# Allocating the gather rings after the shared work area in SBUF instead of ahead of it

## The diff under test

The declarations of dist, u_ring, v_ring, tile_io, gain_row and front move to other places in the same list; edge, a tensor of 24 floats that nothing reads or writes, is left out. No instruction, no size and no order of work is changed, only SBUF addresses. Before, the rings stand ahead of front, right behind hist, dist and edge; after it front stands behind the mixers' small tensors, and the rings behind front (26,118 floats).

```diff
         self.hist = sb("hist", [P, XCH, B_CONV - 1])
-        self.dist = sb("dist", [P, 2 * P])
-        self.edge = sb("edge", [P, 24])
-        self.u_ring = sb("u_ring", [P, RU, D])
-        self.v_ring = sb("v_ring", [P, RV, D])
-        self.tile_io = sb("tile_io", [P, 2, D])
-        self.gain_row = sb("gain_row", [P, D])
-        self.front = sb("front", [P, 26118])
         self.state = sb("state", [P, B_WIDTH])
...
         self.hm = sb("hm", [P, 52])
+        self.dist = sb("dist", [P, 2 * P])
         self.a_max = sb("a_max", [P, GT, A_HEADS])
...
         self.c_sum = sb("c_sum", [P, GT, C_HEADS])


+        self.front = sb("front", [P, 26118])
         cut = lambda at, n: self.front[:, at:at + n]
...
+        self.u_ring = sb("u_ring", [P, RU, D])
+        self.v_ring = sb("v_ring", [P, RV, D])
         self.z_early = self.v_ring[:, 4:4 + GT, :]
         self.z_late = cut(18432, 2048).rearrange("p (t n) -> p t n", n=B_WIDTH)
         self.seg_early = [self.v_ring[:, 2 * t:2 * t + 2, :] for t in range(GT)]
+        self.tile_io = sb("tile_io", [P, 2, D])
+        self.gain_row = sb("gain_row", [P, D])
         self.rs = sb("rs", [P, TILES])
```

## The program it belongs to

```python
def peer_ffn(u, w_query, sub_keys, expert_u, expert_v):
    ...
    best_s, best_pos = lax.top_k(cand_s, PEER_TOPK)
    best_i = jnp.take_along_axis(cand_i, best_pos, axis=-1)
    gates = jax.nn.softmax(best_s, axis=-1)
    ...
    def block(args):
        xt, it, gt = args                       # 128 tokens, 128 experts for each
        ue = jnp.take(expert_u, it, axis=0)
        ve = jnp.take(expert_v, it, axis=0)
        act = jax.nn.gelu(jnp.einsum("td,ted->te", xt, ue), approximate=False) * gt
        return jnp.einsum("te,ted->td", act, ve)

def reference(...):
    h = x
    for i in range(DEPTH):
        u = rmsnorm(h, mix_norm[i])
        ...                                     # mixers A, B, C
        h = h + jnp.concatenate([y_a, y_b, y_c], axis=-1) @ w_out[i]
        h = h + peer_ffn(rmsnorm(h, ffn_norm[i]), peer_w_query[i], peer_sub_keys[i], peer_u[i], peer_v[i])
        gate = jax.nn.sigmoid(rmsnorm(h, ple_norm[i]) @ ple_w_gate[i])
        h = h + gate * (p[i] @ ple_w_proj[i])
    return h
```

## Baseline

| | |
|---|---|
| median of 3 runs | 3416.38 us (3413.22 to 3421.12) |
| profiled execution, its own time | 3421.12 us |
| span of the profile | 3419.4 us |
| PE busy | 2391.2 us (70%) |
| DVE busy | 2208.8 us (65%) |
| POOL busy | 1961.5 us (57%) |
| ACT busy | 821.2 us (24%) |
| HBM read / written | 1274.57 MB / 24.20 MB |

### Profiler output for the unedited kernel

How to read it: one execution, slowest core, us unless ns; L and a number is a source line. 1 busy time by engine, 2 the same in 40 slices (tenths; PEclk the granted TensorE clock), 3 DMA queues, 4 the chain that set the end, 5 groups by cost and what they waited for, 6 DMA issues and landing times. The chain is left out here.

```text
span 3419.4 us, 33893 instructions
## 1 busy us (share of the span) xinstructions
PE 2391.2 (70%) x10824; PEld 1166.7 (34%) x10824; DVE 2208.8 (65%) x5390; ACT 821.2 (24%) x2007; POOL 1961.5 (57%) x2064
## 2 busy tenths in 40 slices
PE   8999497868877777757878777657835554555436
PEld 5754255533333444322333454322311111111101
DVE  1344878766556887685566887676557777677750
ACT  2442233331232233221132233221111111111100
POOL 0001556546555666575665666575677777777763
PEclk9999798778989877878989887878966676777768
DMA  5436999989999999999999999999999999999995
GB/s 188 155 106 239 385 401 417 330 328 399 420 419 420 420 406 406 388 399 420 420 419 420 419 415 398 387 395 420 418 419 419 419 419 419 419 419 419 419 419 233
DMA packets 353239, 1297.54 MB, mean 379 GB/s; under 512 B 39192, under 2 KB 61984, under 8 KB 333608
## 3 DMA queue, kind: packets, MB, share of 16 engines
q0 software_dynamic: 294912, 1073.87, 78.0%
q1 hardware_dynamic: 58152, 221.51, 16.5%
HBM read 1274.57 MB, written 24.20 MB: 380 GB/s over the span
## 5 line engine op out<-in xcount | busy, mean ns | idle before, releaser
L942 POOL DMA_INDIRECT u_ring<-peer_u,idx_u x882 | 842.9, 956 | 1020.7 <-DVE dots L1700 515.9
L1700 DVE CUSTOM_DVE_ANT_0 u_ring<-u_ring,ps 128x1024 f32<-128x1024 f32 x882 | 1060.8, 1217 | 434.9 <-DMA u_ring<-peer_u,idx_u 426.2
L2147 PE MATMUL ps<-v_ring,spread 128*32 128x512 f32 x3744 | 652.7, 831 | 650.7 <-DMA v_ring<-peer_v,idx_v 650.7
L956 POOL DMA_INDIRECT v_ring<-peer_v,idx_v x936 | 897.5, 959 | 318.8 <-issue 268.3
L2147 PEld LDWEIGHTS ps<-v_ring,spread 128*32 128x32 f32 x3744 | 132.7, 135 | 988.2 <-issue 985.7
L1885 PE MATMUL ps<-front 128*128 128x512 f32 x1024 | 457.6, 602 | 1.2 <-ACT front L1201 1.0
L1885 PEld LDWEIGHTS ps<-front 128*128 128x128 f32 x1024 | 193.7, 193 | 264.2 <-issue 264.0
L1700 DVE CUSTOM_DVE_ANT_0 front<-front,ps 128x1024 f32<-128x1024 f32 x142 | 172.5, 1220 | 96.4 <-DMA front<-peer_u,idx_u 94.7
L2080 PE MATMUL ps<-front 128*128 128x512 f32 x512 | 225.2, 596 | 0.4 <-DVE front L1606 0.4
L2004 PE MATMUL ps<-front 128*128 128x256 f32 x768 | 181.3, 390 | 0.6 <-DVE a_max L1464 0.6
L2004 PEld LDWEIGHTS ps<-front 128*128 128x128 f32 x768 | 145.5, 195 | 46.0 <-issue 26.9
(11 more groups left out here) (256 smaller groups left out, 2957.5 us busy)
## 6 DMA issues: line engine op xcount, KB each, us to landing
front<-weight_blocks SPq DMA_DIRECT2D x140, 1024.0 KB
v_ring<-peer_v,idx_v POOLq DMA_INDIRECT x936, 16.9
u_ring<-peer_u,idx_u POOLq DMA_INDIRECT x882
front<-x SPq DMA_DIRECT2D x16, 512.0 KB, 7.1
scores<-front SPq DMA_DIRECT2D x32, 256.0 KB, 7.9
s_in<-scores SPq DMA_DIRECT2D x64, 128.0 KB
front<-c_bias_all SPq DMA_DIRECT2D x32, 192.0 KB, 5.6
front<-cs_rows SPq DMA_DIRECT2D x6, 1024.0 KB, 8.1
```

The source lines that it names most:

```text
L942: nc.gpsimd.indirect_dma_start(row, None, io["peer_u"][0], bass.IndirectOffsetOnAxis(ap=k.idx_u[:, t % 2, j:j + 1], axis=0)).then_inc(here ...
L956: nc.gpsimd.indirect_dma_start(row, None, io["peer_v"][0], bass.IndirectOffsetOnAxis(ap=k.idx_v[:, m % 2, column:column + 1], axis=0)).the ...
L1700: nc.vector.tensor_tensor_reduce(out=row, in0=row, in1=k.un_ps, scale=1.0, scalar=0.0, op0=ALU.mult, op1=ALU.add, accum_out=k.dots[:, t % ...
L2147: last = mm(k.acc_ps[32 * j:32 * j + 32, half * 512:(half + 1) * 512], centres[:, at:at + 32], row[:, half * 512:(half + 1) * 512], start= ...
```

## Expected

The prediction took the DMA engines to bound the kernel from about 300 us; a guessed 1.3% of the ring rows' 2,275 us, +29 us, gave 3445 us. Its loss ranged from nothing to 5%, with 3405 us for the other side.

## Timing with the edit

Slower: a run takes 1.2% more time than it did.

The kernel after takes 3457.39 us (median of 4 runs, 3449.0 to 3461.93), against 3416.27 us before (4 runs, 3413.22 to 3421.12): 41 us or 1.2% slower, ratio 1.0117 [1.0102, 1.0132].

What follows compares the result with a forecast made beforehand.

Steps and rivals of the forecast that it cites:

- DMA bounds the kernel, and the loss would be a loss of transfer time: From about 300 us on, DMA engines bound the kernel at share 0.98 to 1.03; writing the ring rows lies on the path.
- VectorE's and TensorE's instructions would keep their durations: Both engines read the same contiguous rows after the change, so their instruction durations were expected unchanged.
- The work area front would keep its place against 256 B, and only the ring rows would pay: front starts 80,640 B earlier, 315 times 256 B, keeping its alignment; only writes of u_ring and v_ring rows were priced.
- The ring rows would pay for leaving a 64 B boundary: Rows of 4,096 B in u_ring and v_ring go from 64 B boundaries to 32 B past one, so writes may slow.
- The prediction's estimate from that split: A ring row off a 256 B boundary needs 17 transactions for 16; at equal cost each, 6%, some +140 us.
- The price, 1.3% of the ring rows' transfer time, +29 us: Guessed loss on writing gathered ring rows, 953 MB taking 2,275 us at 419 GB/s, giving 3445 us.
- The upper bound: At most 5% loss on ring row writes, as an earlier stretch at 395 GB/s is some 6% below the last.
- The price is a sum over ring rows, 23 us for each per cent: 882 + 936 ring gathers take 2,275 us; each per cent that such a write loses costs 23 us.
- The way to the other side, fewer collisions at the new place, 3405 us: Offset costs nothing; gathers into moved buffers collide less with engine accesses, giving back half a per cent of 2,275 us; no chance stated.

## Afterwards

### Why the prediction was right, and where its steps were not

The main cause: with u_ring and v_ring both 32 B past a multiple of 256 B, the DMA engines, which bound the kernel from about 300 us on, take longer over the gathered rows. With the rings put back on a multiple of 256 B and the new order kept, the kernel took 3419.29 us; with the old order and the rings 32 B off it took 3457.82 us, against 3457.39 us for the change itself. The order of the tensors has no part in it that these runs show.

**DMA bounds the kernel, and the loss would be a loss of transfer time: right.** The gathers' packets together took 2650.1 us of all 16 engines before and 2685.9 us after, +36 us, as much as the spans of the two profiled executions differ by (3419.4 and 3455.7 us). VectorE's wait for rows of u_ring grew by 38 us (426.2 to 464.2 us).

**VectorE's and TensorE's instructions would keep their durations: right for VectorE,** whose dot products took 1217 and 1218 ns. TensorE's values matmuls show a mean of 831 and 853 ns, but their ends are modelled, and with the order changed and the rings on a multiple of 256 B they showed 842 ns at no loss of time, with the old order and the rings 32 B off 844 ns at the whole loss. The time does not follow them.

**The work area front would keep its place against 256 B, and only the ring rows would pay: right in the addresses, incomplete in the effect.** Packets of 8,192 B, nearly all of which fill front with weights, slowed down as well: 1.0% of them took 1 to 30 ns over their usual 309 ns before, and 31.2% after. Transfers whose own addresses are aligned get slower beside those that are not. All 19,456 of them together cost only 2.3 us more (395.1 to 397.4 us of all 16 engines).

**The ring rows would pay for leaving a 64 B boundary: the wrong boundary.** The prediction named 64 B for the rings and 256 B for front, and did not settle which one counts. Rings 64 B past a multiple of 256 B took 3461.03 us, as much as 32 B past one, and 128 B past one 3450.69 us. With v_ring and front 256 B past a multiple of 512 B and u_ring 32 B off, the time was 3426.21 us, so a multiple of 256 B is enough. That the argument came out right is luck here: 32 B off misses both.

The Trainium skill ("DMA: Bandwidth & Descriptors", How a descriptor splits into AXI transactions) splits a descriptor at multiples of 256 B, so that a row off one needs one piece more. The boundary agrees with these runs (3461.03 and 3450.69 us at 64 and 128 B, 3419.29 us at 0). The prediction's estimate from that split, 6% for 17 pieces in place of 16 if each costs alike, does not: where gathers run nearly alone the rate fell from 420 GB/s to between 411 and 414, which is 1.4 to 2.1%, and the whole kernel lost 1.2%.

**The price, 1.3% of the ring rows' transfer time, +29 us: too small.** The ring gathers' 953 MB at 419 GB/s are 2,275 us, and the percentage was a guess between bounds. The upper bound came from the rate of 395 GB/s in a stretch with other traffic, which says nothing of unaligned writes. The term measured +41 us, 1.8% of the 2,275 us. That the guess came as near as that was luck, as the next step shows.

**The price is a sum over ring rows, 23 us for each per cent: wrong in kind.** By such a sum half of the rows would cost half. But v_ring alone 32 B off (936 of the 1,818 ring gathers) cost 9 us, u_ring alone (the other 882) about 7 us by the medians, and both 41 us. The packets tell the same: 2.0% and 1.5% of the gathers' packets were long (1 to 30 ns over 159) with one ring off, 46.3% with both.

Long packets come in bursts. Of 1,991 single microseconds of the kernel after in which more than 90 gathered rows began, 1,101 had over 70% long ones, 163.1 ns a row in the mean, and 447 had fewer than 10%. With v_ring alone off there were 12 with over 70%, with u_ring alone 7. Other traffic thins the bursts: in stretches of 2 us between 300 and 2,100 us of the kernel after with no packet of the queue of the plain DMAs (q1) 63% of the rows were long, and where that queue moved over half of the bytes 26%.

The order of the gathers shows what makes a burst, if the gathers' packets, in order of their starts, are put down to the gathers 128 by 128. For most of the run GpSimd issues gathers of u_ring and v_ring by turns, so that with one ring off each gather that is off stands between two aligned ones. Near the end twelve gathers of v_ring follow one another. Of their 1,536 rows 887 were long with v_ring alone off, hardly any in the first two gathers and over 60% in each from the fourth on; with u_ring alone off none was. Between 2,400 and 3,300 us of the kernel after, where aligned rows in front take turns with the rings, 6% of the rows were long in a gather that was off and came right behind an aligned one, and about 70% from the sixth gather off in a row on. So it takes a run of gathers that are off. A reading that fits all of this is that a DMA engine has some slack at 159 ns a row, makes up on an aligned row what one that is off cost it, and falls behind only over a run of rows that are off. The slack is inferred from the pattern; no run measured it by itself. Nor do the packets account for every microsecond: over the 16 engines the gathers' packets took 3.5 us (v_ring alone off) and 4.4 us (u_ring alone off) more than before, of 5.2 and 7.6 us by which the profiled spans were longer.

**The way to the other side, fewer collisions at the new place, 3405 us: did not happen.** The new order with aligned rings gave a ratio of 1.0006 [0.9994, 1.0017].

### What to carry to other kernels

In a kernel bound by DMA, start each buffer that takes a stream of large rows (here gathered rows of 4,096 B) on a multiple of 256 B in SBUF. An odd-sized tensor ahead of it (here front with its 26,118 floats) moves everything behind it, and a pad of some floats that looks unused may be what holds a ring in place. Such a loss shows in no instruction: look for a DMA share that is as full as before at a lower rate, and try a pad before blaming the order. Do not judge an alignment by putting one buffer of several off or back, either: here, where the gathers of two rings take turns, the first ring that is off cost 7 to 9 us, the second over 30.

### What was not expected of the hardware

- Effects of two rings do not add: 9 and 7 us alone, 41 us together. What makes packets long is a run of gathers that are off: with v_ring alone off, 887 of 1,536 rows of twelve such gathers in a row were long, and 2.0% of all gathered rows.
- 128 B past a multiple of 256 B costs less (ratio 1.0082 [1.0065, 1.0098]) than 32 B past one (1.0121 [1.0104, 1.0138]) or 64 B (1.0127 [1.0110, 1.0144]); why was not tried. The packets do not show it as a sum: the gathers' packets together took 2684.1 us of all 16 engines at 128 B off, 2683.2 us at 64 B.
- An aligned packet of 4,096 B takes 159 ns almost without scatter: 98.7% of 262,144. With the rings 32 B off, the long ones spread over some 160 to 172 ns.
